# Gate vectors turned on TensorE, and a new order of the first transfers and roots

### What does this kernel compute?

```python
def second_block(x, c, positions, ada_w, ada_b, norm_g, final_g, ff_w13, ff_w2, ...):
    c_act = jax.nn.silu(c)
    for l in range(DEPTH_2):
        mod = c_act @ ada_w[l] + ada_b[l]
        sh1, sc1, g1, sh2, sc2, g2, sh3, sc3, g3 = jnp.split(mod, N_ADA, axis=-1)
        h = modulate(x, norm_g[l, 0], sh1, sc1)
        x = x + 0.5 * g1[:, None] * swiglu(h, ff_w13[l, 0], ff_w2[l, 0])
        h = modulate(x, norm_g[l, 1], sh2, sc2)
        ...
        x = x + g2[:, None] * y
        h = modulate(x, norm_g[l, 2], sh3, sc3)
        x = x + 0.5 * g3[:, None] * swiglu(h, ff_w13[l, 1], ff_w2[l, 1])
    return rms_norm_2(x, final_g)
```

### Which lines change?

Each gate gets a stage on TensorE that transposes its eight columns into eight rows of 128. ScalarE copies these rows out of PSUM into a new tile (grow), and GpSimd writes that tile to the row in HBM. The stage waits for the parameters of this gate only, where it waited for the latest parameters of any kind. At the start, the two roots of the first norm stand among GpSimd's small transfers, the first after the positions and the second after the lambda vectors; mem is asked for on SyncE's queue behind the first three weight units, not on ScalarE's; the high part of the second weight unit comes before the first norm's transposed chunks on ScalarE; and TensorE makes 20 products of the identity with itself before the parameters are turned, 4 before the first row tile is turned and 6 behind it.

```diff
--- before.py
+++ after.py
@@ -101,6 +101,7 @@
         self.ada_n = 0
         self.ada_open = []
         self.ada_t = None
+        self.ada_done = {}
         self.ada_closed = 0
         self.ada_room = 0
         self.last_fill = None
@@ -319,7 +320,8 @@
 
         self.n_gates += 1
         self.ada_needed(layer, m)
-        self.stage("gate", last=self.ada_t, need=self.x_ready, n=self.n_gates, layer=layer, m=m)
+        last = max(self.ada_done[layer, 2 * m + i] for i in range(2))
+        self.stage("gate", last=last, t=self.T.add("A"), need=self.x_ready, n=self.n_gates, layer=layer, m=m)
 
     def turned(self, kind, n, who, **kw):
 
@@ -370,6 +372,7 @@
         if half:
             self.ada_open.remove(m)
             self.ada_closed += 1
+            self.ada_done[m["layer"], m["b"]] = t
         return [("ada_out", dict(m, half=half, t=t))]
 
     def ada_flush(self):
@@ -773,6 +776,7 @@
         gdiff = sb("gdiff", [P])
         gateb = sb("gateb", [48])
         gates = sb("gates", [NT, 48])
+        grow = sb("grow", [P])
         pos = sb("pos", [2, NT], I32)
         posf = sb("posf", [2, NT])
         freq = sb("freq", [48])
@@ -1051,6 +1055,8 @@
 
             for u, (src, a, b, _) in enumerate(p.units):
                 slot = u % RING
+                if u == RING:
+                    sy.dma_start(zc[:, :, 0:D], A["mem"][0].rearrange("(t p) d -> p t d", p=P)).then_inc(mem_loaded, 16)
                 if u >= RING:
                     sy.wait_ge(w_lo, u - RING + 1)
                 dst = raw[:, slot, 0:a * b].rearrange("p (a b) -> p a b", a=a)
@@ -1091,7 +1097,14 @@
 
                 pe.wait_ge(w_lo, at(j, lambda j: u(j) + 1))
 
+            def warm(n):
+
+                for _ in range(n):
+                    pe.matmul(ps[:, 0, 0:P], ident[:, :], ident[:, :], start=True, stop=True)
+
             def params(st):
+                pe.wait_ge(consts_set, 2)
+                warm(20)
                 pe.wait_ge(prm_loaded, 16 * N_PRM_DMA)
                 pe.wait_ge(consts_set, N_CONST)
                 turn(st["rounds"][0], [(prm_rows[0:N_PRM, :], 0, N_PRM)])
@@ -1128,8 +1141,12 @@
                     turn(t, [(xn[:, tt, (4 * q + c) * P:(4 * q + c + 1) * P], c * P, P) for c in range(4)])
 
             def edge(st):
+                if st["acc"] is None:
+                    warm(4)
                 if not st["last"]:
                     edge_turns(st, 0)
+                if st["acc"] is None:
+                    warm(6)
 
             def edge_post(st):
                 edge_turns(st["edge"], 1)
@@ -1441,7 +1458,11 @@
                                              w2s[:, 1, 0:HD], start=True, stop=True)
                     last.then_inc(t_ready, 1)
 
-            table = dict(params=params, edge=edge, edge_post=edge_post, norm_turn=norm_turn, linear=linear, mlp=mlp, qk1=turns_of, qk_cross=turns_of,
+            def gate(st):
+                pe.wait_ge(t_dve, T.emptied("D", st["last"]))
+                turn(st["t"], [(mod[:, st["layer"], 8 * st["m"]:8 * st["m"] + 8], 0, P)])
+
+            table = dict(params=params, edge=edge, edge_post=edge_post, gate=gate, norm_turn=norm_turn, linear=linear, mlp=mlp, qk1=turns_of, qk_cross=turns_of,
                          q_mla=turns_of, k_mla=turns_of, q_nsa=turns_of, k_nsa=turns_of, w_nsa=turns_of,
                          o_T=turns_of, attend=attend, out_first=out_first, out_rest=out_rest, cmp_hid=cmp_hid, cmp_turn=cmp_turn, cmp_out=cmp_out)
             for st in p.stages:
@@ -1465,8 +1486,6 @@
             act.dma_start(pe_rows[0:32, :], A["nsa_cmp_pe_2"][0].rearrange("v (c q) d -> (v c) (q d)", q=2)).then_inc(prm_loaded, 16)
             for l in range(2):
                 act.dma_start(ab_rows[0:72, l, :], A["ada_b_2"][l].rearrange("(a b) -> a b", b=P)).then_inc(prm_loaded, 16)
-            act.dma_start(zc[:, :, 0:D], A["mem"][0].rearrange("(t p) d -> p t d", p=P)).then_inc(mem_loaded, 16)
-
             def edge_squares(st, key, tt, hs=(0, 1)):
 
                 e = st[key]
@@ -1539,6 +1558,7 @@
                     edge_scale(st, 0)
                     if st["acc"] is None:
                         edge_squares(st, "x", 1)
+                        split_hi(act, st["late"])
                     else:
                         split_hi(act, st["late"])
                         edge_squares(st, "x", 1, (0,))
@@ -1548,7 +1568,6 @@
                     split_hi(act, st["late"])
                     edge_squares(st, "x", 1)
                 elif st["acc"] is None:
-                    split_hi(act, st["late"])
                     act.wait_ge(t_dve, 1)
                     act.activation(cact[:, :], prm[:, C_COL:C_COL + KC], ACT.Silu).then_inc(cact_ready, 1)
                 else:
@@ -1746,7 +1765,13 @@
                     act.wait_ge(t_ready, t + 1)
                     act.activation(hid_rows[0:32, kv, :], tbank(t)[0:32, 0:P], ACT.Silu).then_inc(t_act, 1)
 
-            table = dict(edge=edge, edge_post=edge_post, norm_stats=norm_stats, norm_rows=norm_rows, norm_split=norm_split,
+            def gate(st):
+                act.wait_ge(t_ready, st["t"] + 1)
+                if st["n"] > 1:
+                    act.wait_ge(gate_kept, 16 * (st["n"] - 1))
+                act.activation(grow[0:8, :], tbank(st["t"])[0:8, 0:P], ACT.Copy).then_inc(t_act, 1)
+
+            table = dict(edge=edge, edge_post=edge_post, gate=gate, norm_stats=norm_stats, norm_rows=norm_rows, norm_split=norm_split,
                          linear=linear, mlp=mlp, qk1=turns_of, qk_cross=turns_of,
                          q_mla=turns_of, k_mla=turns_of, q_nsa=turns_of, k_nsa=turns_of, w_nsa=turns_of, o_T=o_T,
                          attend=attend, conv=conv, cmp_rows=cmp_rows, cmp_hid=cmp_hid,
@@ -2357,12 +2382,30 @@
             const(pool.memset(kcz[:, :, :], 0.0), True)
             assert n_set[0] == N_CONST
 
+            n_steps = [0]
+
+            def g_step(ins):
+                n_steps[0] += 1
+                ins.then_inc(g_done, 1)
+                pool.wait_ge(g_done, n_steps[0])
+
+            def root(st, key, tt):
+                e = st[key]
+                n = e["n"]
+                pool.wait_ge(ss_act, e["squares"][tt])
+                g_step(pool.tensor_scalar(ms[:, n % 2, tt:tt + 1], ss[:, n, tt, 0:1], ss[:, n, tt, 1:2], e["eps"],
+                                          ALU.add, ALU.add))
+                pool.tensor_tensor(rstd[:, n, tt:tt + 1], ms[:, n % 2, tt:tt + 1], mhalf[:, 0:1], ALU.pow
+                                   ).then_inc(rstd_ready, 1)
+
             for i in range(2):
                 for t in range(NT):
                     small(pos[:, i, t:t + 1], A["positions_2" if i else "positions"][0, t * P:(t + 1) * P].rearrange("(p a) -> p a", a=1))
+            root(p.stages[1], "x", 0)
             small(freq[:, :], A["rope_freq"].partition_broadcast(P))
             for i, name in enumerate(("lambda_q1", "lambda_k1", "lambda_q2", "lambda_k2")):
                 small(lamb[:, i, :], A[name][0].partition_broadcast(P))
+            root(p.stages[1], "x", 1)
             small(sink[:, :], A["sinks"][0].partition_broadcast(P))
             small(gdiff[:, :], A["g_diff"][0].partition_broadcast(P))
             small(gateb[:, :], A["nsa_gate_b_2"][0].partition_broadcast(P))
@@ -2381,21 +2424,10 @@
                                        ).then_inc(rstd_ready, 1)
 
             def edge(st):
+                if st["acc"] is None:
+                    return
                 for key, tt in st["norms"]:
-                    e = st[key]
-                    n = e["n"]
-                    pool.wait_ge(ss_act, e["squares"][tt])
-                    g_step(pool.tensor_scalar(ms[:, n % 2, tt:tt + 1], ss[:, n, tt, 0:1], ss[:, n, tt, 1:2], e["eps"],
-                                              ALU.add, ALU.add))
-                    pool.tensor_tensor(rstd[:, n, tt:tt + 1], ms[:, n % 2, tt:tt + 1], mhalf[:, 0:1], ALU.pow
-                                       ).then_inc(rstd_ready, 1)
-
-            n_steps = [0]
-
-            def g_step(ins):
-                n_steps[0] += 1
-                ins.then_inc(g_done, 1)
-                pool.wait_ge(g_done, n_steps[0])
+                    root(st, key, tt)
 
             def g_count(ins):
                 n_steps[0] += 1
@@ -2429,9 +2461,8 @@
             def gate(st):
 
                 scr = gate_rows[st["n"] - 1]
-                pool.wait_ge(t_dve, T.emptied("D", st["last"]))
-                pool.dma_start(scr.rearrange("(k p) -> p k", p=P), mod[:, st["layer"], 8 * st["m"]:8 * st["m"] + 8],
-                               allow_slow_non_contiguous=True).then_inc(gate_kept, 16)
+                pool.wait_ge(t_act, T.emptied("A", st["t"]))
+                pool.dma_start(scr.rearrange("(k p) -> k p", p=P), grow[0:8, :]).then_inc(gate_kept, 16)
                 pool.wait_ge(gate_kept, 16 * st["n"])
                 pool.wait_ge(x_ready, st["need"])
```

### What does the profiler show before the change?

One profiled execution on the slowest core, in us unless ns is written; L12 is line 12 of the kernel. 1 busy time (PEld: TensorE's weight loads), 2 busy tenths in 40 slices (PEclk: granted clock), 3 DMA queues, 4 the chain that ended last, 5 costly groups with the idle time before them and its releaser, 6 DMA issues.

```text
span 1569.8 us, 18525 instructions
## 1 busy us (share of the span) xinstructions
PE 1464.9 (93%) x7116; PEld 1208.6 (77%) x7116; DVE 1068.4 (68%) x1439; ACT 730.6 (47%) x1085; POOL 76.1 (5%) x130
## 2 busy tenths in 40 slices
PE   4998798999998999989899999899999889899998
PEld 3886577788887888878778888688887768688886
DVE  3797664767676776675567767677767678676554
ACT  5545354544435444355464434444335656454443
POOL 7100000000000000020000000000000000000000
PEclk9999799999999999999799999999999989999999
DMA  7861251587874987746149788488774720465651
GB/s 240 285 240 65 75 193 56 197 291 267 279 247 145 311 263 253 257 152 175 54 162 315 255 275 254 147 280 299 256 255 162 193 90 1 161 227 189 214 187 42
DMA packets 189116, 314.26 MB, mean 200 GB/s; under 512 B 6959, under 2 KB 100454, under 8 KB 189030
## 3 DMA queue, kind: packets, MB, share of 16 engines
q1 hardware_dynamic: 148528, 231.82, 45.8%
q10 hardware_dynamic: 38678, 76.69, 13.6%
q0 software_dynamic: 1824, 4.57, 0.9%
HBM read 311.99 MB, written 1.07 MB: 199 GB/s over the span
## 4 chain that ended last, share of the span: by engine, by line
PE 74%; DVE 12%; ACT 6%; issue 3%; DMA 3%; POOL 2%; ACTq 0%; POOLq 0%; DVEq 0%
PE ps L1078 22%; PE ps L1080 21%; PE ps L1079 21%; PE ps L1087 4%; DVE wlo L1036 3%; PE ps L1374 2%; ACT whi L1030 2%; PE ps L1214 1%; PE ps L1329 1%; DMA qT<-in_ada_w 1%; DVE tmp L1823 1%; DVE rmax L2109 1%; DMA raw<-in_nsa_w_out 1%; ACT xn L1478 1%; DVE sp L2106 1%
## 5 line engine op out<-in xcount | busy, mean ns | idle before, releaser
L1036 DVE TENSOR_TENSOR wlo<-raw,whi 128x2048 fp32r<-128x2048 f32 (+2 forms) x175 | 396.7, 2271 | 126.6 <-ACT whi L1030 126.3
L1078 PE MATMUL ps<-whi,aT 128*128 128x512 f32 (+3 forms) x1000 | 404.5, 405 | 17.2 <-DVE aTl L1811 11.5
L1080 PE MATMUL ps<-wlo,aT 128*128 128x512 f32 (+3 forms) x1000 | 392.2, 392 | 0.0
L1079 PE MATMUL ps<-whi,aTl 128*128 128x512 f32 (+3 forms) x1000 | 391.8, 392 | 0.0
L1030 ACT ACTIVATE whi<-raw 128x2048 fp32r<-128x2048 f32 (+2 forms) x175 | 330.6, 1894 | 63.7 <-PE ps L1080 29.3
L1078 PEld LDWEIGHTS ps<-whi,aT 128*128 128x128 f32 x1000 | 191.4, 191 | 61.2 <-issue 19.5
L1080 PEld LDWEIGHTS ps<-wlo,aT 128*128 128x128 f32 x1000 | 191.0, 191 | 40.4
L1079 PEld LDWEIGHTS ps<-whi,aTl 128*128 128x128 f32 x1000 | 191.9, 192 | 35.0
L1644 ACT ACTIVATE hT<-ps 128x256 fp32r<-128x256 f32 (+1 forms) x102 | 42.2, 413 | 316.0 <-PE ps L1087 267.4
L1078 PE MATMUL ps<-whi,hT 128*128 128x512 f32 (+1 forms) x364 | 140.3, 387 | 2.8 <-ACT z L1622 1.4
L1080 PE MATMUL ps<-wlo,hT 128*128 128x512 f32 (+1 forms) x364 | 138.3, 382 | 0.0
(11 more groups left out here) (246 smaller groups left out, 2000.3 us busy)
## 6 DMA issues: line engine op xcount, KB each, us to landing
raw<-in_ff_w SPq DMA_DIRECT2D x176, 512.0 KB, 4.9
raw<-in_ff_w SPq DMA_DIRECT2D x44, 1024.0 KB, 5.4
qT<-in_ada_w ACTq DMA_DIRECT2D x36, 1024.0 KB, 6.5
pT<-in_ada_w ACTq DMA_DIRECT2D x36, 1024.0 KB, 7.4
raw<-in_w_up SPq DMA_DIRECT2D x16, 1024.0 KB, 5.8
raw<-in_w_down SPq DMA_DIRECT2D x16, 1024.0 KB, 5.1
raw<-in_w_in SPq DMA_DIRECT2D x9, 1024.0 KB, 9.0
raw<-in_w_ckv SPq DMA_DIRECT2D x8, 1024.0 KB, 5.2
```

Source lines behind the costliest of these rows:

```text
L1036: dve.tensor_tensor(lo_of(u), raw_of(u), hi_of(u).bitcast(F32), ALU.subtract).then_inc(w_lo, 1)
L1078: pe.matmul(out_ap, hi, w, start=start, stop=False)
L1079: pe.matmul(out_ap, lo, w, start=False, stop=False)
L1080: return pe.matmul(out_ap, hi, wl, start=False, stop=stop)
```

### How long did it take before?

| what | value |
|---|---|
| time before, median of 3 runs | 1567.01 us (1566.04 to 1570.48) |
| profiled execution, its own time | 1571.55 us |
| span of the profile | 1569.8 us |
| mean granted TensorE clock | 0.971 |
| TensorE busy (matmul) | 1464.9 us, 93% |
| VectorE busy | 1068.4 us, 68% |
| ScalarE busy | 730.6 us, 47% |
| GpSimd busy | 76.1 us, 5% |
| TensorE on the chain that ended last | 74% |

### What was expected?

It took TensorE as idle behind a serial chain in the first 30 us and as the bound at six gate stretches. Sum: 7.3 - 0.5 - 0.5 + 0.2 = 6.5 us, so 1560.5 us, range 1555.5 to 1565.5.

### Faster or slower?

Faster: a run takes 1.0% less time than it did.

| | before | after |
|---|---|---|
| median | 1568.55 us (4 runs) | 1555.36 us (4 runs, 1543.76 to 1557.91) |
| ratio | | 0.9899, 95% interval 0.9854 to 0.9945 |
| span of the profiled execution | 1569.8 us | 1541.9 us |

The kernel is 13.2 us faster by the medians, and 15.8 us by the ratio. The profiled execution after is the fastest of its runs.

The account below looks back on a forecast made before the run.

Parts of the forecast that it names:

- 7.3 us at the start: First 30 us: first wlo 5.8 us earlier, and TensorE's 1.47 us wait on aTl removed by the earlier second whi.
- 1.0 us given back there: At the start: 0.5 us for identity products in the way, 0.5 us for more transfers sharing the weight load's bandwidth.
- 0.2 us net from the gates: At the six gates: 1.1 us from relieved weight loads, less 0.9 us for six transposes on TensorE.
- who waited for the gate's row: At the gates: only 1.9 us of waiting in all put down to the gate rows' broadcast, so little saved.
- all six writes' pressure on the loads: At the gates: 1.1 us gained as the scattered writes no longer press the weight loads.
- The turns themselves: At the gates: six transposes on TensorE at 0.15 us each with bank waits, 0.9 us of cost.
- The moved root: At the start: root follows the four position transfers, rstd ends near 10.3 us instead of 16.69, first wlo 5.8 us earlier.
- The identity products: At the start: they fill TensorE's idle time and raise the clock; a few may stand 0.5 us in the way.
- The gift back to the weight load: Behind the start's chain, a 9.00 us weight load wait: moves with the chain, 0.5 us lost to shared bandwidth.
- The earlier high part of the second weight unit (whi): At the start: put ahead of the norm's evictions, it removes TensorE's 1.47 us wait on aTl at 29.15 us.

Follow-up runs that it names:

- timed again: The changed kernel, unchanged, timed a second time beside the kernel before: 1552.47 us against 1568.58, ratio 0.9908 (0.9876 to 0.9941).
- the pair profiled first: The whole change in its first timing against the kernel before: 1555.36 us against 1568.55, ratio 0.9899 (0.9854 to 0.9945).

### Why the prediction had the right direction and half the size

The forecast was 1560.5 us, 6.5 us faster, from 7.3 us at the start, 1.0 us given back there, and 0.2 us net from the gates. The measured gain was 13.2 us by the medians, and 16.1 us when timed again (15.8 and 14.4 us by the ratios). It has two causes in different places. With the new start alone (roots, high part of the second weight unit, mem and identity products, but the gates as before) the kernel took 1564.43 us against 1571.58, or 7.2 us less; the forecast had 6.3 us for it. With the gates' part alone it took 1558.94 us, or 12.6 us less; the forecast had 0.2 us. The direction was right for the reason given, the start; the half that is missing is the gates.

**The main cause of what was missed: the gate's scattered write holds up the weight loads.** The forecast asked who waited for the gate's row, found 1.9 us, and took 1.1 us, from no row, for all six writes' pressure on the loads. That was the step that failed: the cost falls on transfers that have nothing to do with the gate, and it was 8.3 us at one gate alone. In the kernel before, the write of 4 KB as 1024 elements of 4 bytes cut what the core moved from 356 GB/s to 87 in the NSA projection, and ScalarE waited 6.7 us for a weight load. Held back until no load was under way, the same write let that wait fall to 0.9 us, and the stretch from VectorE's gate biases to its first compressed keys fell from 38.0 to 29.7 us. With the gates' part alone the stretch took 29.5 us. In the NSA projection it is the moment of the write that helps: by its way over TensorE and ScalarE the change issues it only behind the stretch. A second place, the fourth gate, cost TensorE 1.4 to 5.8 us of idle time in the four traces with the scattered write there and none in the four with rows: a load of the ada weights came late and stood ahead of TensorE's input in VectorE's order. Rows were written beside the same load, about 8 us later in the order of work, and it landed in 5.7 us, not in 15.1 to 19.6; a scattered write at that moment was not tried. At the first gate, where both forms were written at the same moment with loads under way, the core moved 30 GB/s beside the scattered write and 243 to 337 GB/s beside and behind the rows. The turns themselves were priced safely: the forecast had 0.9 us for the six, and in the kernel after VectorE's lead falls by 0.15 us at the fourth and at the sixth, and not at the first, third and fifth.

The Trainium skill's page "DMA: Bandwidth & Descriptors", section "Issuing engines are not separate DMA queues", says that transfers from all engines run on the same 16 DMA engines and interleave. This case's trace agrees: a GpSimd write took SyncE's loads down to 30 GB/s for 8 us at the first gate. Its section "Rules for kernel authors" says that a strided last dimension lowers to one descriptor per element and should be made contiguous. The trace agrees in the time: GpSimd waited 62.6 us for the six scattered writes and 18.3 us for the six in rows; the number of descriptors is not shown by any run here.

**The idle time had a second price.** TensorE was without work for 6.5 us in the NSA projection before and for 1.6 us after. The 23 us from 1253.6 us, which hold the end of that wait and the work behind it, had a mean granted clock of 0.70 before; the 17 us at that place after had 0.90. So a wait longer by 4.9 us came to 7.4 us in the stretch (38.0 against 30.6). The three traces that have the scattered write there wait 6.3 to 7.0 us, and their stretches are 37.7 to 38.0 us. The clock does not follow this wait alone: with the change timed again TensorE waited 1.7 us, yet the granted clock was 0.50 from 1239.9 to 1243.3 us, and the stretch took 32.3 us.

**The moved root was priced rightly.** Said: the first norm's root ends near 10.3 us, and the low part of the first weight unit (wlo) starts 5.8 us earlier. Measured: 10.37 us and 6.2 us. With the roots moved alone VectorE makes its first copy of keys (into kz, 129.9 us before) 5.6 us earlier.

**The identity products had the wrong sign.** The forecast charged them 0.5 us for standing in the way and named the clock without a price. Without them that copy came 7.1 us earlier than before, with them 8.8 to 10.6 us. In the first 18 products alone they bring 1.4 to 2.0 us (6.2 us without them, 4.2 to 4.8 with them), because the first projection then starts at 0.23 us a product and not at 0.43. The trace of the kernel before showed the loss: TensorE's first products lay 0.43 us apart until 26.9 us. The Trainium skill's page "TensorE: Matmul & The Clock Gate", in its Part 1, says that the array's clock follows how busy it has lately been and starts at the lower of its two levels; the spacings of 0.43 and 0.23 us agree.

**The gift back to the weight load did not come.** The forecast took 0.5 us off for transfers that share the bandwidth. ScalarE's wait for w_in loads in the first 62 us fell from 7.2 to 5.7 us.

**The earlier high part of the second weight unit (whi) did what was said of it.** The forecast had 1.5 us for TensorE's wait for the low part of the first row tile, halfway through its products. With the roots moved alone that wait was 1.9 us, and with the second whi moved too it was at most 0.3 us. At the copy of keys the second whi and the later mem gave 1.5 us together (7.1 less 5.6). That is less than the 1.7 us by which the clock alone moved it, in a kernel with the old start.

**What stays open.** By the traces the gain is 10.2 to 10.6 us at the start and 5.7 to 7.4 us in the NSA stretch, or 16 to 18 us together, and more where the fourth gate's idle time counts. The medians gave 13.2 and 16.1 us; the intervals allow up to 22.9 and 19.5 us. How much of the gap is the clock, which differs from run to run, was not separated: in the pair profiled first, the 1.8 us that VectorE's lead gained at the fourth gate were lost again within 40 us, while the mean granted clock was 0.96 after and 1.00 before. The two parts alone sum to 19.8 us. Rows were not written beside the NSA projection's load, since with rows the write there came later, and the scattered write was not moved at the other gates.

### What carries over to other kernels?

A transfer that nobody waits for is not free: look at what the other queues move while it is under way, and at which wait ends late there, not only at who waits for its own tile. A write that scatters single elements belongs where no load is needed soon, or is turned into rows first. Where TensorE waits at the start of a kernel, products without use ahead of the first real ones can pay: here 1.4 to 2.0 us in the first 18 real ones.

### What did the runs show of the hardware that was not expected?

Behind a write of 4 KB in elements of 4 bytes GpSimd stood idle for 10.4 us on average (62.6 us for six). Beside such a write the core moved 30 GB/s for 8 us in one place and 87 GB/s for 6 us in another, where 250 and 356 GB/s had flowed just before. The DMA engines were busy for 31% of the first stretch and 82% of the second, so full engines do not explain both; what holds the loads up is not shown. Behind the same bytes as eight rows GpSimd stood idle for 3.1 us on average (18.3 us for six), with 243 GB/s beside one of them. In the one case where a scattered write went out with no load under way, TensorE stayed busy beside it (12.0 of 12 us).
